# Down's last four row tiles as seven products of halves

**Trace summary.** How to read it: one execution, slowest core, us unless ns; L and a number is a source line. 1 busy time by engine, 2 the same in 40 slices (tenths; PEclk the granted TensorE clock), 3 DMA queues, 4 the chain that set the end, 5 groups by cost and what they waited for, 6 DMA issues and landing times.

```text
span 1254.6 us, 26782 instructions
## 1 busy us (share of the span) xinstructions
PE 1229.1 (98%) x10819; PEld 1029.6 (82%) x10819; DVE 899.8 (72%) x1443; ACT 626.2 (50%) x1043; POOL 269.6 (21%) x509
## 2 busy tenths in 40 slices
PE   9999999999999999999999999999989999999997
PEld 7866687888888888888888888887778888888886
DVE  5456759999998533378887888777699999983332
ACT  6234466656556322245565565546566556553221
POOL 2003500100100200047554655554011001000000
PEclk9999999999999999999999999999999999999999
DMA  7658647887772532111213231232588777523212
GB/s 263 218 182 272 199 138 202 222 207 197 190 193 77 182 107 106 67 68 35 85 51 102 68 101 54 83 102 83 159 231 204 195 205 193 145 76 139 93 46 69
DMA packets 47887, 175.97 MB, mean 140 GB/s; under 512 B 6266, under 2 KB 8570, under 8 KB 41499
## 3 DMA queue, kind: packets, MB, share of 16 engines
q1 hardware_dynamic: 41434, 151.29, 36.6%
q0 software_dynamic: 6336, 23.07, 10.1%
HBM read 163.23 MB, written 11.11 MB: 139 GB/s over the span
## 4 chain that ended last, share of the span: by engine, by line
PE 85%; DVE 8%; ACT 3%; DMA 2%; issue 1%; POOL 1%; SPq 0%; DVEq 0%; POOLq 0%; ACTq 0%
PE P L2494 31%; PE P L2139 27%; PE P L2555 10%; DMA arena<-w_gu 2%; PE P L2744 2%; DVE wl L1913 1%; PE P L2805 1%; PE P L2730 1%; PE P L2564 1%; DVE wl L1436 1%; PE P L2217 1%; PE P L2570 1%; PE P L2774 1%; PE P L2349 1%; PE P L2738 1%
## 5 line engine op out<-in xcount | busy, mean ns | idle before, releaser
L2139 PE MATMUL P<-arena,wh 128*128 128x260 f16 x1816 | 276.1, 273 | 1.7 <-DVE hT L1644 1.3
L2139 PEld LDWEIGHTS P<-arena,wh 128*128 128x128 f16 x1816 | 175.5, 97 | 29.8 <-DVE hT L1644 1.5
L2494 PE MATMUL P<-zh,wh 128*128 128x260 f16 x704 | 194.3, 276 | 3.1 <-DVE wl L1722 3.0
L2494 PE MATMUL P<-zh,wl 128*128 128x260 f16 x704 | 193.3, 275 | 0.0
L2494 PE MATMUL P<-zl,wh 128*128 128x260 f16 x704 | 193.0, 274 | 0.0
L2494 PE MATMUL P<-arena,wh 128*128 128x260 f16 x1056 | 179.5, 274 | 3.4 <-ACT arena L1008 2.8
L2139 PE MATMUL P<-arena,wl 128*128 128x260 f16 x908 | 174.5, 273 | 0.0
L2494 PE MATMUL P<-arena,wl 128*128 128x260 f16 x528 | 144.3, 273 | 0.0
L2494 PEld LDWEIGHTS P<-arena,wh 128*128 128x128 f16 x1056 | 102.8, 98 | 18.8 <-issue 3.6
L997 ACT ACTIVATE wh<-arena 128x1024 f16<-128x1024 f32 x90 | 94.6, 1053 | 43.6 <-PE P L2494 37.4
L1722 DVE SCALAR_TENSOR_TENSOR wl<-arena,wh 128x1024 f16<-128x1024 f32 x90 | 109.5, 1221 | 9.1 <-ACT wh L997 8.9
(11 more groups left out here) (418 smaller groups left out, 2498.6 us busy)
## 6 DMA issues: line engine op xcount, KB each, us to landing
arena<-w_gu SPq DMA_DIRECT2D x66, 512.0 KB, 6.0
stage<-w_in SPq DMA_DIRECT2D x23, 1024.0 KB, 5.0
stage<-w_gu SPq DMA_DIRECT2D x44, 512.0 KB, 6.0
stage<-w_dn SPq DMA_DIRECT2D x16, 1408.0 KB, 6.1
arena<-w_gu POOLq DMA_DIRECT2D x34, 512.0 KB, 7.6
arena<-cache_k SPq DMA_DIRECT2D x32, 256.0 KB, 3.6
stage<-w_out SPq DMA_DIRECT2D x8, 1024.0 KB, 5.3
arena<-cache_v SPq DMA_DIRECT2D x32, 256.0 KB, 3.0
```

The costliest lines, as they stand in the source:

```text
L2139: mm = nc.tensor.matmul(pm[j][:, c, :], w[:, wslot, o:o + 128], x[:, k, c * CH:(c + 1) * CH], start=(k == first and w is wh and x is xh), ...
L2494: mm = nc.tensor.matmul(bank, w[:, o:o + 128], x[:, k, :], start=(i in (0, 1, 3) and k == 0 and w is ringh and x is xh), stop=(k == 3 and ...
```

**Old kernel.**

| | us |
|---|---|
| median of 3 runs | 1255.91 (1255.65 to 1255.92) |
| the profiled execution's own time | 1256.46 |
| its span | 1254.6 |
| TensorE matmuls busy | 1229.1 (98%) |
| VectorE busy | 899.8 (72%) |
| ScalarE busy | 626.2 (50%) |
| GpSimd busy | 269.6 (21%) |
| share of the 16 DMA engines' time taken by the hardware queue | 36.6% |

**Task.**

```python
def rms_norm(x, g):
    y = x * lax.rsqrt(jnp.mean(x * x, -1, keepdims=True) + EPS)
    return y * g

def swiglu(h, w_gu, w_d):
    gu = h @ w_gu
    return (jax.nn.silu(gu[..., :D_FF]) * gu[..., D_FF:]) @ w_d

def reference(...):
    hp, hs = x_prompt, x_sample
    for layer in range(DEPTH):
        ...
        hp = hp + yp
        hs = hs + ys
        hp = hp + swiglu(rms_norm(hp, norm_ffn[layer]), w_gate_up[layer], w_down[layer])
        hs = hs + swiglu(rms_norm(hs, norm_ffn[layer]), w_gate_up[layer], w_down[layer])
    y_prompt = rms_norm(hp, norm_final)
    y_sample = rms_norm(hs, norm_final)
    ...
```

**Patch.** In both layers down's row tiles 0 to 3 stay as they were. Tiles 4 and 5 and tiles 6 and 7 become two pairs. A pair has 2 row tiles by 2 halves of columns by 2 halves of the inner dimension (the even and the odd blocks of 128 rows of 11 activation units), and takes seven products, each of 11 x 3 matmuls of 260 columns. For this, sums T1 to T4 of weight halves are formed on VectorE (128 x 1408 each) and converted on ScalarE and VectorE into a ring of four slots. Four sums of activation blocks per unit are formed too: for units 5 to 8 in the gate stage beside the units that follow them, for the others behind down's first four tiles, five of these after adding `fh` and `fl` back together. A bank is accumulated into by up to four products of a pair, and is added into `hT` after each of them, as one quarter (128 x 260) of a pair of tiles. The loads of masks, convolution state and gates, and GpSimd's masks, begin after all activation sums. The final norm takes its columns in the other order and the last two tiles together.

```diff
-PHASES = (("in0", 8, 2, KD * 256), ("out0", 4, 2, KD * 256), ("dn0", 8, 1, UNIT),
-          ("in1", 16, 2, KD * 256), ("out1", 4, 2, KD * 256), ("dn1", 8, 1, UNIT))
+PHASES = (("in0", 8, 2, KD * 256), ("out0", 4, 2, KD * 256), ("dn0", 4, 1, UNIT),
+          ("in1", 16, 2, KD * 256), ("out1", 4, 2, KD * 256), ("dn1", 4, 1, UNIT))
...
-PRODUCTS, FINALS, COPIES = 14 * NG, 10 * NG, 6 * NG
+PRODUCTS, FINALS, COPIES = 14 * NG + 14, 10 * NG, 6 * NG
 PIECES = {NB7 - 9: 0, NB7 - 8: 1}
-CONVERSIONS = NB7 + len(PIECES)
-SUMS = [x for n in range(NG) for x in (("T2", n), ("T4", n))]
+GATE_CONVERSIONS = NB7 + len(PIECES)
+CONVERSIONS = GATE_CONVERSIONS + 14
+SUMS = [x for n in range(NG) for x in (("T2", n), ("T4", n))] + [(t, NG + r) for r in range(2) for t in ("T3", "T1", "T2", "T4")]
 SUM_AT = {x: i + 1 for i, x in enumerate(SUMS)}
+RING4 = (0, 1, 2, 3, 0, 1, 2, 3, 0, 1, 2, 3, 2, 3)
+CONVERT_AFTER = {0: 4, 1: 5, 2: 6, 3: 7, 5: 8, 6: 9, 7: 10, 8: 11, 10: 12, 11: 13}
+ALONG, BEHIND = (5, 6, 7, 8), (10, 9, 0, 1, 2, 3, 4)
+ACTIVATED = [x for n in range(NG) for x in [("f", n)] + ([("s", n)] if n in ALONG else [])] + [("s", n) for n in BEHIND]
+ACTIVATED_AT = {x: i + 1 for i, x in enumerate(ACTIVATED)}
+ACTIVATIONS = len(ACTIVATED)
...
+        T14 = [arena[:, TS_AT + 1408 * i:TS_AT + 1408 * i + 1408].rearrange("p (k c) -> p k c", c=128) for i in range(2)]
+        def half(kind):
+            if kind[0] == "T":
+                return T14[kind == "T1"]
+            i, j = int(kind[1]) - 1, int(kind[2]) - 1
+            return stage[:, j, :].rearrange("p (k two c) -> p two k c", two=2, c=128)[:, i]
+        def ring4(t, m):
+            return t[:, 1408 * RING4[m]:1408 * RING4[m] + 1408].rearrange("p (k c) -> p k c", c=128)
+        def sums_of(n, lo):
+            if n < 3:
+                at = XS_AT + 1040 * n
+            elif n not in ALONG:
+                at = SX_AT + 4160 + 1040 * (3, 4, 9, 10).index(n)
+            else:
+                at = SX_AT + 1040 * ALONG.index(n)
+            return arena[:, at + 520 * lo:at + 520 * lo + 520].bitcast(f16).rearrange("p (q t) -> p q t", t=CH)
+        def down_operand(n, q, lo):
+            f = (fh, fl)[lo]
+            return {0: f[:, 2 * n, 0:CH], 1: f[:, 2 * n + 1, 0:CH], 2: f[:, 2 * n + 1, CH:T]}[q] if q < 3 else (
+                sums_of(n, lo)[:, q - 3])
...
+        def half_banks(r):
+            return {"A": 6 + r, "B": r, "C": 2 + r}
...
+            def pair_load(r, j, layer):
+                sp.dma_start(stage[:, j, :], w_dn[layer][4 + 2 * r + j]).then_inc((ld21, ld22)[j], 16)
+            def first_pair(layer):
+                first = FIRST_UNIT[("dn0", "dn1")[layer]]
+                for j in range(2):
+                    sp.wait_ge(hi_ready, first + 3 + j)
+                    sp.wait_ge(lo_ready, first + 3 + j)
+                    pair_load(0, j, layer)
+            def second_pair(layer):
+                base = CONVERSIONS * layer + GATE_CONVERSIONS
+                for j, m in ((0, 3), (1, 6)):
+                    sp.wait_ge(c_lo, base + m + 1)
+                    sp.wait_ge((ld21, ld22)[j], 16 * ((NG + 2) * layer + NG + 1))
+                    pair_load(1, j, layer)
...
+            def sums_high_part(p, x, layer):
+                act.wait_ge(prod_done, activated(layer, "s", p))
+                nc.scalar.activation(sums_of(p, 0), quad(uts[x]), ACT.Copy).then_inc(f_hi, 1)
+            def convert_half(m, layer):
+                r, i = divmod(m, 7)
+                kind = KINDS[i]
+                if kind[0] == "T":
+                    act.wait_ge(t_sum, len(SUMS) * layer + SUM_AT[kind, NG + r])
+                else:
+                    act.wait_ge((ld21, ld22)[int(kind[2]) - 1], 16 * ((NG + 2) * layer + NG + r + 1))
+                nc.scalar.activation(ring4(ringh, m), half(kind), ACT.Copy, scale=-WS if kind == "B11" else WS
+                                     ).then_inc(c_hi, 1)
...
+                        if n - 1 in ALONG and pos == 3:
+                            sums_high_part(n - 1, (n - 1) % 2, layer)
...
+                convert_half(0, layer)
+                convert_half(1, layer)
+                norm_tile(b, 3)
+                act.wait_ge(mm_done, first + 4)
+                convert_half(2, layer)
+                convert_half(3, layer)
+                for m in range(14):
+                    if m in CONVERT_AFTER:
+                        act.wait_ge(f_mm, down_done(layer, m))
+                        convert_half(CONVERT_AFTER[m], layer)
+                    if m == 7:
+                        norm_tile(b, 4)
+                        norm_tile(b, 5)
+                    if m == 11 and layer == 0:
+                        act.wait_ge(w_in[0], 16 * (FIRST_UNIT["in1"] // 2 + 1))
+                        split_rest("in1", 0)
+                if layer == 0:
+                    norm_tile(b, 6)
+                    norm_tile(b, 7)
+                    act.wait_ge(w_in[1], 16 * (FIRST_UNIT["in1"] // 2 + 1))
+                    act.wait_ge(f_mm, PRODUCTS)
+                    split_rest("in1", 1)
...
+                act.wait_ge(dn_out, 2 * 14 - 1 + c)
+                nc.scalar.activation(sq[:, :, cs], hT[:, KD - 2:KD, cs], ACT.Square).then_inc(sq_half, 1)
+                for k in (KD - 2, KD - 1):
+                    ins = nc.scalar.activation(yfs[1][:, k - 4, cs], hT[:, k, cs], ACT.Copy,
+                                               scale=par[:, P_FIN + k:P_FIN + k + 1])
+                ins.then_inc(yf_half, 1)
...
+            def half_sum(kind, r, layer):
+                base = CONVERSIONS * layer + GATE_CONVERSIONS
+                sums = len(SUMS) * layer
+                if kind == "T3":
+                    dve.wait_ge(ld22, 16 * ((NG + 2) * layer + NG + r + 1))
+                    dve.wait_ge(c_lo, base + (6 if r else 0))
+                    a, b = half("B12"), half("B22")
+                elif kind == "T1":
+                    dve.wait_ge(ld21, 16 * ((NG + 2) * layer + NG + r + 1))
+                    dve.wait_ge(c_lo, base + (5 if r else 0))
+                    a, b = half("B12"), half("B11")
+                elif kind == "T2":
+                    dve.wait_ge(t_sum, sums + SUM_AT["T1", NG + r])
+                    dve.wait_ge(c_lo, base + 7 * r + 2)
+                    a, b = half("T1"), half("B22")
+                else:
+                    dve.wait_ge(c_lo, base + 7 * r + 3)
+                    a, b = half("T2"), half("B21")
+                nc.vector.tensor_tensor(half(kind), a, b, ADD).then_inc(t_sum, 1)
+            def half_low(m, layer):
+                kind = KINDS[m % 7]
+                dve.wait_ge(c_hi, CONVERSIONS * layer + GATE_CONVERSIONS + m + 1)
+                nc.vector.scalar_tensor_tensor(out=ring4(ringl, m), in0=half(kind), scalar=-WS if kind == "B11" else WS,
+                                               in1=ring4(ringh, m), op0=MUL, op1=SUB).then_inc(c_lo, 1)
+            def half_convert(m, layer):
+                r, i = divmod(m, 7)
+                half_low(m, layer)
+                if i == 1:
+                    half_sum("T2", r, layer)
+                if i == 2:
+                    half_sum("T4", r, layer)
+            def leave_quarter(m, layer):
+                r, i = divmod(m, 7)
+                bank = half_banks(r)["ABACABA"[i]]
+                j, c, sign = ((0, 0, -1), (1, 1, -1), (0, 1, -1), (0, 0, 1), (1, 1, 1), (0, 1, 1), (1, 0, 1))[i]
+                k, cs = 4 + 2 * r + j, slice(c * CH, (c + 1) * CH)
+                dve.wait_ge(f_mm, down_done(layer, m))
+                nc.vector.scalar_tensor_tensor(out=hT[:, k, cs], in0=P[:, bank, 0:CH], scalar=sign / WS,
+                                               in1=hT[:, k, cs], op0=MUL, op1=ADD).then_inc(dn_out, 1)
+            def activation_sums(p, x, layer):
+                g, u = gts[x], uts[x]
+                v = quad(g)
+                if p in BEHIND[2:]:
+                    link(nc.vector.tensor_tensor(g.rearrange("p (a t) -> p a t", a=2), fh[:, 2 * p:2 * p + 2, :],
+                                                 fl[:, 2 * p:2 * p + 2, :], ADD))
+                else:
+                    dve.wait_ge(prod_done, activated(layer, "f", p))
+                link(nc.vector.tensor_tensor(quad(u)[:, 0:2, :], v[:, 0:2, :], v[:, 1:4:2, :], SUB))
+                link(nc.vector.tensor_tensor(u[:, 2 * CH:3 * CH], g[:, 0:CH], u[:, CH:2 * CH], SUB))
+                nc.vector.tensor_tensor(u[:, 3 * CH:4 * CH], g[:, 2 * CH:3 * CH], u[:, 2 * CH:3 * CH], SUB
+                                        ).then_inc(prod_done, 1)
+            def activation_sums_low(p, x, layer):
+                dve.wait_ge(f_hi, activated(layer, "s", p))
+                nc.vector.tensor_tensor(sums_of(p, 1), quad(uts[x]), sums_of(p, 0), SUB).then_inc(f_lo, 1)
...
+                        if n - 1 in ALONG and i == 1:
+                            activation_sums(n - 1, (n - 1) % 2, layer)
                         if n >= 1 and i == 3:
```

(141 more changed lines are left out.)

55 lines of the change are left out of this document (25 added, 30 removed).

**Effect.** The edit cost 0.85% of the run time.

The changed kernel takes 1266.66 us (median of 4 runs, 1265.52 to 1267.38) against 1255.91 us before (1255.65 to 1256.1). The ratio is 1.0085, with a 95% interval of 1.0067 to 1.0102: it is slower by some 0.85%. The forecast was 1247 us. The runs of one kernel lie up to 2.4 us apart (the kernel before: 1255.69 to 1258.11 in 13 runs), so a difference of two medians is good to about 1 or 2 us.

What follows compares the result with a forecast made beforehand. TensorE was taken to bound the kernel at both changed places. 1255.9 - 14.8 (matmuls removed) + 4.6 (gate stall) + 0.8 (down stall) + 0.7 (tail) = 1247.2 us; predicted 1247 us, range 1242 to 1252.

Steps and rivals of the forecast that it cites:

- The saving: Down, TensorE: four tiles' 528 matmuls become 462, 66 fewer per layer, 7.4 us, and 14.8 us for both layers.
- perhaps 0.4 us of stall per layer: Down: fourteen products of 3.7 us each ask for about 3 us of VectorE, near the limit; 0.8 us in the sum.
- the sums of seven units, which were to fit behind four tiles: Down, VectorE: seven units' sums, about 25 us, were said to fit behind four tiles of 14.8 us.
- A term that was too small: the gate stage: Beside four gate units, VectorE's lag was to stall TensorE 2.3 us per layer, 4.6 us in total.
- VectorE's 2.7 us per unit: Gate stage: VectorE's added work per unit, a 520-wide subtraction, two of half that width and one 1040-wide low part.
- The debt of 5.6 us: Gate stage: VectorE falls behind by about 1.4 us per unit, 5.6 us after four.
- The tolerance: Gate stage: VectorE may lag some four products less the conversion by the weight ring, only about 3.5 us by output banks.
- A term that was too small: the tail: After the last product: squaring and weighting two tiles in place of one was to add about 0.7 us.
- The way to a slower kernel that the prediction named: Full gate debt (11 us) plus down's 28 products each 0.2 us late (6 us) gives 1257 us; slower: chance 0.03.

**Why the prediction was wrong.**

The forecast was 1247 us; the changed kernel took 1266.66 us against 1255.91 before (ratio 1.0085, 1.0067 to 1.0102). Four of down's eight row tiles had been turned into fourteen products of halves per layer, with sums of weights and activations formed on VectorE.

**The main cause.** One instruction stood too late in VectorE's queue. In both layers down's third half product adds into the bank of the first, and may begin only when VectorE has read the first's quarter. In layer 0 that read was queued behind tile 3's norm, two conversions, a weight sum and a square sum: the product was done at about 482.2 us and the read came at 490.49. In layer 1 the queue was the same without the norm, and VectorE also waited 2.59 us for ScalarE in it. TensorE sat idle for 5.00 us in layer 0 and 3.82 us in layer 1, and ran at a granted clock of 0.50 (1.2 GHz) for a while, so that the product took 5.96 and 5.40 us in place of 3.66. With that one read moved ahead of the conversions, and nothing else changed, the kernel took 1255.12 us: 11.5 us less. By the traces (5.00 - 0.77) + 3.82 = 8.1 us of it is idle time and (5.96 - 3.66) + (5.40 - 3.66) = 4.0 us the slow clock, 12.1 us together; a later wait in layer 1 grew by 0.4 us (1.58 in place of 1.16).

**What was right.** The saving was sized well: 66 matmuls fewer per layer, each 0.112 us, 14.8 us in all. The half products lie 3.66 us apart where nothing holds them, so fourteen take 51.2 us where four plain tiles 14.76 us apart took 59.0: 7.8 us per layer, 15.6 in all.

**The step that failed: "perhaps 0.4 us of stall per layer" in down.** It compared amounts of work: about 3 us of VectorE for a product of 3.7 us. The amounts were near enough: with a low part of 1.62 us, 8 weight sums of 1.62 us for 14 products and a leaving of 0.43 us it is 3.0 us per product. What it left out was order at the seam. Behind tile 3 everything is due at once, and the read that TensorE needed first was last. VectorE was also late when it got there: the sums of seven units, which were to fit behind four tiles, and the first weight sums and conversions left tile 3's bank waiting for 4.4 us (done at 477.5, read at 481.87); what that lateness alone costs no run shows. The measured cost of the late read is 11.5 us by the run above. In a kernel that has the early read and leaves out the gate stage's sums (down reads another unit's sums in their place, so its matmuls are all there and its results are wrong) TensorE still waited 4.1 us in down, for quarters and low parts. The term was 0.8 us for both layers, and measured 15.6.

**A term that was too small: the gate stage.** VectorE's 2.7 us per unit was right: the sums and the low part show 0.69, 0.43, 0.43 and 1.23 us. The debt of 5.6 us follows from these and the 1.3 us of idle time per unit; no row measures it, but from 350 to 400 us VectorE was busy for 49.22 of 50 us. The tolerance was wrong. The banks were taken to allow a lag of 3.5 us, leaving 2.3 us of stall per layer (5.6 - 3.5 is 2.1); but VectorE's queue puts conversions between one read and the next, and TensorE waited 0.5 and 1.0 us for banks, and 0.8 us for a low part, which the ring of converted weights was to keep ahead. From 350 to 425 us TensorE's records fall from 228, 228 and 227 to 219, 214 and 217 per 25 us, 33 matmuls or 3.7 us, and the stage grew by 3.5 us in layer 0 and 3.9 in layer 1. With these sums alone added to the old kernel it took 1263.89 against 1256.2 us, 7.7 us more; 4.6 had been forecast. They were 7.9 us when taken away from the kernel with the early read (1247.26 against 1255.12 us).

**A term that was too small: the tail.** 0.7 us was given for squaring two tiles; the stretch from the last read of a bank to the end grew by 2.4 us, from 8.5 to 10.9. The first half's statistic (the mean square of its columns, a matmul) now stands behind the last product, and ScalarE worked on it when the second half's data were ready: their square began 1.3 us later. That this is the reason for the whole 2.4 us is read from the trace and was not tried by a run.

**The sum as measured:** -15.6 + 11.5 (order) + 7.8 (gate sums) + 4.1 (other waits in down) + 2.4 (tail) = +10.2 us; the medians differ by 10.75 us. Without the order's and the gate sums' terms it is -9.1 us, and the kernel with the early read and without the gate stage's sums took 8.9 us less than the kernel before (1247.26 against 1256.2 us). The way to a slower kernel that the prediction named, full debt in the gates (11 us) and every half conversion late by 0.2 us (6 us), was put at 1257 us; with its saving of 14.8 and its 0.7 us for the tail these terms add up to 1258.8. The kernel came out beyond either, and by another way: not 28 small waits but one long one in each layer.

VectorE's instructions ran in the order in which the program queued them in every timeline shown. The Trainium skill, PSUM — Partial Sum Buffer, Engine vs sequencer instructions, says that the queues of ScalarE, VectorE and GpSimd are strictly first in, first out; the trace agrees, with the bank's read in layer 0 beginning 8.3 us after its product was done while VectorE worked through what stood ahead of it.

**What to carry to other kernels.**

When work moves to an engine that follows the bottleneck, compare the order of its queue at each seam, not the totals alone: for each thing that the bottleneck needs next, add up what stands ahead of it from the moment at which it could start. Put a short read of a bank (0.42 us here) ahead of long conversions (1.62 us) that are needed later. An engine that is 93% busy beside the bottleneck (46.47 of 50 us here) has no room for a seventh more work (2.7 us in a unit of 18.8 us). It falls behind, and what then counts is the shallowest thing between the two engines: here not only the ring of converted weights but the banks, whose reads stood behind conversions.

**What the runs showed of the hardware.**

A single long wait of TensorE can cost more than its length. The waits of 5.00 and 3.82 us each came with a granted clock of 0.50 for several microseconds, 2.3 and 1.7 us lost on top; waits of about 1 us in the same stage did not (0.77 us, clock 1.00). Between these the same wait went either way. At the start of layer 1's gate stage every kernel here waits 3.0 us for a low part; the clock then fell to 0.50 in the profiles of the kernel before, of the one with the gate sums added and of the one without them, and not in the changed kernel's, nor with the early read alone. The stretches with this wait, in the kernel before and in the changed one (the granted clock is the third number from the end):

```profile
900.00:925.00 25.00, 21.95 (x188) 18.46 (x187) 24.36 (x39) 18.74 (x30) 2.57 (x3) 0.96 0.91 270
...
925.00:950.00 25.00, 20.16 (x173) 16.89 (x173) 24.11 (x30) 17.86 (x26) 2.57 (x3) 1.00 0.73 197
```

The Trainium skill, TensorE: Matmul & The Clock Gate, HAM oscillation — how this bites in real kernels, tells of the same loss in a kernel whose waits for DMA between groups of matmuls bring the lower clock back each time. The trace of the half products agrees, with 5.96 us for a product of 3.66; the wait of 3.0 us brought it back in three profiles of five.

VectorE and GpSimd seem to have slowed each other. GpSimd's masks now fall into layer 0's seam, and there a low part took 1.80 us, where it otherwise takes 1.62, and two weight sums 3.65 us, where layer 1 has 3.15. GpSimd at that time and a little later:

```profile
477.26 1.64 POOL L798 TENSOR_SCALAR_AFFINE_SELECT arena<-arena 128x128 f32<-128x128 f32 x1
...
482.69 0.34 POOL L798 TENSOR_SCALAR_AFFINE_SELECT arena<-arena 128x128 f32<-128x128 f32 x1
```

The same selection took 1.64 us beside VectorE's conversion and 0.34 us between VectorE's long instructions. That is 0.8 us on layer 0's seam ((3.65 - 3.15) + (1.80 - 1.62) + (1.78 - 1.62)), and product 0 there waited 1.06 us for its low part, which layer 1's did not. That the masks are the cause was not tried by a run.
